# Closing the modulation sums by products with a column of ones instead of transposes and a VectorE sum

### What is the reference?

```python
c_act = jax.nn.silu(c)
cc_act = jax.nn.silu(c_ctx)
...
mod = (c_act @ mod_w[i] + mod_b[i])[:, None, :]
sh1, sc1, g1, sh2, sc2, g2 = jnp.split(mod, N_MOD, axis=-1)
h_lat = modulate(rms_norm(x, norm_mix_g[i]), sh1, sc1)
if is_attn or ctx_updated:
    mod_c = cc_act @ mod_w[i] + mod_b[i]
    csh1, csc1, cg1, csh2, csc2, cg2 = jnp.split(mod_c, N_MOD, axis=-1)
    h_ctx = modulate(rms_norm(ctx_s, norm_mix_g[i]), csh1, csc1)
...
x = x + g1 * y_lat
x = x + g2 * sq_relu_mlp(modulate(rms_norm(x, norm_mlp_g[i]), sh2, sc2), mlp_w1[i], mlp_w2[i])
```

### Which lines change?

In `pe_finish` each 128 x 128 block of the sums is now the weights of a product with one column of ones, and all results of a closing lie side by side in bank 4, one column each. In the first stage each such product is followed by a second one into the same column, which adds the part from `rows` with a column of the identity. VectorE no longer reduces 1024 columns per half: it adds the bias to the eight columns of each half, straight from PSUM. The buffers `mod_part` and `start_part` and the semaphore `mod_summed` go; the bias of the first stage is added chunk by chunk.

```diff
--- before.py
+++ after.py
@@ -144,7 +144,6 @@
         gain = sb("gain", [P, 2 * KB])
         gate_bias = sb("gate_bias", [P, KB])
         ones = sb("ones", [P, P])
-        mod_part = sb("mod_part", [P, 2, SLAB // P])
         neg_sink = sb("neg_sink", [P, HEADS])
         sm = sb("sm", [P, 2, 4])
         rs_a, rs_r = sb("rs_a", [P, 32]), sb("rs_r", [P, 32])
@@ -169,7 +168,6 @@
             w3 = sb("w3", [HID, 2, 2, 512], scope=s)
             decay = sb("decay", [P, 2, 2, 512], scope=s)
             taps = sb("taps", [P, 2, 2, 512], scope=s)
-            start_part = sb("start_part", [P, 2, 4 * SLAB // P], scope=s)
             spec = sb("spec", [P, 4, 512], scope=s)
             acc_odd = sb("acc_odd", [P, 2, SLAB], scope=s)
             rows = sb("rows", [2, SLAB], scope=s)
@@ -240,7 +238,7 @@
         start_free = [sem(f"start_free{j}") for j in range(START_RING)]
         rows_copied, start_turned, start_summed = sem("rows_copied"), sem("start_turned"), sem("start_summed")
         sq_summed, stat_summed = sem("sq_summed"), sem("stat_summed")
-        mod_cols, mod_ready, mod_summed = sem("mod_cols"), sem("mod_ready"), sem("mod_summed")
+        mod_cols, mod_ready = sem("mod_cols"), sem("mod_ready")
         started = sem("started")
         silu_exp, silu_v = sem("silu_exp"), sem("silu_v")
         squares, square_sums = sem("squares"), sem("square_sums")
@@ -379,8 +377,9 @@
             e.wait_ge(mod_ready, fin + 1)
             for h in range(n_acc):
                 for b in range(half):
-                    mm = e.transpose(ps[:, 4 + 2 * h + b // 4, (b % 4) * P:(b % 4 + 1) * P],
-                                     acc[:, h, b * P:(b + 1) * P], ident)
+                    at = h * half + b
+                    mm = e.matmul(ps[:, 4, at:at + 1], acc[:, h, b * P:(b + 1) * P], ones[:, 0:1],
+                                  start=True, stop=True)
             mm.then_inc(mod_cols, 1)
 
 
@@ -410,13 +409,9 @@
         def dve_finish(e, fin, dests):
 
             e.wait_ge(mod_cols, fin + 1)
-            for h in range(len(dests)):
-                ins = e.tensor_reduce(mod_part[:, h], ps[:, 4 + 2 * h:6 + 2 * h, :].rearrange("p a (b k) -> p (a b) k", k=P),
-                                      AX.X, ALU.add)
-            ins.then_inc(mod_summed, 1)
-            e.wait_ge(mod_summed, fin + 1)
             for h, at in enumerate(dests):
-                ins = e.tensor_tensor(mod[:, ds(at, half)], mod_part[:, h], vec("mod_b", at, half), ALU.add)
+                ins = e.tensor_tensor(mod[:, ds(at, half)], ps[:, 4, h * half:(h + 1) * half], vec("mod_b", at, half),
+                                      ALU.add)
             ins.then_inc(mod_ready, 1)
             e.wait_ge(mod_ready, fin + 2)
 
@@ -937,10 +932,11 @@
                     e.wait_ge(start_free[15 % START_RING], 2 * c + 3)
                     for w in range(2):
                         for b in range(half):
-                            e.transpose(ps[:, 4 + 2 * w + b // 4, (b % 4) * P:(b % 4 + 1) * P],
-                                        (acc, acc_odd)[par][:, w, b * P:(b + 1) * P], ident)
-                    for b in range(half):
-                        mm = e.transpose(ps[:, 0, 2 * b:2 * b + 2], rows[:, b * P:(b + 1) * P], ident[0:2, 0:2])
+                            out = ps[:, 4, w * half + b:w * half + b + 1]
+                            e.matmul(out, (acc, acc_odd)[par][:, w, b * P:(b + 1) * P], ones[:, 0:1],
+                                     start=True, stop=False)
+                            mm = e.matmul(out, rows[:, b * P:(b + 1) * P], ident[0:2, w:w + 1],
+                                          start=False, stop=True)
                     mm.then_inc(start_turned, 1)
 
             e.wait_ge(sq_summed, 10)
@@ -1418,18 +1414,12 @@
                                         sq[:, k].rearrange("p k t -> p t k"), AX.X, ALU.add).then_inc(sq_summed, 1)
 
                     e.wait_ge(start_turned, c + 1)
-                    for w in range(2):
-                        ins = e.tensor_reduce(mod_part[:, w], ps[:, 4 + 2 * w:6 + 2 * w, :].rearrange(
-                            "p a (b k) -> p (a b) k", k=P), AX.X, ALU.add)
-                    ins.then_inc(silu_v, 1)
-                    e.wait_ge(silu_v, 4 + c)
-                    e.tensor_tensor(start_part[:, :, ds(half * c, half)], mod_part[:],
-                                    ps[:, 0, 0:2 * half].rearrange("p (b w) -> p w b", w=2), ALU.add).then_inc(start_summed, 1)
+                    for w, dst in enumerate((mod, mod_ctx)):
+                        ins = e.tensor_tensor(dst[:, ds(half * c, half)], ps[:, 4, w * half:(w + 1) * half],
+                                              vec("mod_b", half * c, half), ALU.add)
+                    ins.then_inc(start_summed, 1)
             e.wait_ge(start_summed, 5)
-            for w, dst in enumerate((mod, mod_ctx)):
-                ins = e.tensor_tensor(dst[:, 0:2 * KB], start_part[:, w], vec("mod_b", 0, 2 * KB), ALU.add)
-            ins.then_inc(mod_ready, 1)
-            e.sem_inc(mod_summed, 1)
+            e.sem_inc(mod_ready, 1)
             dve_rsqrt(e, 0, ps[:, 1, :], 2 * TOK, 1.0 / D, EPS, rs_tok[:], (square_sums, 8), temps=rn)
 
             dve_rsqrt(e, 1, tap_sums[:], 32, 1.0, EPS, rs_filter[:], (rows_copied, 4))
```

### What does the profiler show before the change?

The page is one execution under the profiler, slowest core; times in us unless marked ns, Lnnn a source line. Parts: engine busy times, 40 slices in busy tenths (PEclk is TensorE's granted clock), DMA queues, the critical chain, the costliest instruction groups (busy, mean ns, idle before and its releaser), DMA issues.

```text
span 2729.2 us, 41835 instructions
## 1 busy us (share of the span) xinstructions
PE 2526.8 (93%) x13492; PEld 2111.7 (77%) x13492; DVE 1995.0 (73%) x2373; ACT 1120.9 (41%) x1494; POOL 0.2 (0%) x4
## 2 busy tenths in 40 slices
PE   7869987797999999999979999999899999999996
PEld 2338884476788888888868788787688888888885
DVE  6788758777987878878768888878675565565654
ACT  2224225643444444444434334233344444444442
POOL 0000000000000000000000000000000000000000
PEclk9989997898999999999999999999899999999998
DMA  8857843474998888888858567576556666666662
GB/s 312 301 187 264 298 159 108 139 259 165 314 311 278 283 278 279 276 283 280 274 172 280 182 226 257 167 252 201 176 181 189 187 190 185 190 186 188 189 185 92
DMA packets 441695, 608.80 MB, mean 223 GB/s; under 512 B 18363, under 2 KB 387228, under 8 KB 439580
## 3 DMA queue, kind: packets, MB, share of 16 engines
q1 hardware_dynamic: 440188, 598.53, 66.9%
q10 hardware_dynamic: 1440, 9.44, 0.9%
HBM read 597.41 MB, written 10.49 MB: 223 GB/s over the span
## 4 chain that ended last, share of the span: by engine, by line
PE 82%; DVE 11%; issue 3%; ACT 2%; DMA 2%; DVEq 0%; SPq 0%; ACTq 0%
PE ps L356 47%; PE ps L365 24%; PE ps L1114 2%; DVE w_lo L395 1%; PE ps L663 1%; PE ps L929 1%; DVE acc L407 1%; PE ps L893 1%; DMA raw<-in_mlp_w 1%; PE ps L1124 1%; DVE hm L715 1%; DVE hm L723 1%; DMA raw<-in_mod_w 1%; DVE lat L729 1%; DVE sm L1508 1%
## 5 line engine op out<-in xcount | busy, mean ns | idle before, releaser
L395 DVE TENSOR_TENSOR w_lo<-raw,w_hi 128x1024 fp32r<-128x1024 f32 x720 | 877.2, 1224 | 523.5 <-ACT w_hi L391 519.3
L391 ACT ACTIVATE w_hi<-raw 128x1024 fp32r<-128x1024 f32 x720 | 760.0, 1060 | 1056.2 <-PE ps L365 892.2
L356 PE MATMUL ps<-lat,w_hi 128*128 128x512 f32 x3200 | 839.2, 399 | 65.6 <-DVE lat L729 58.5
L356 PEld LDWEIGHTS ps<-lat,w_hi 128*128 128x128 f32 x3200 | 587.3, 192 | 177.5 <-issue 49.7
L356 PE MATMUL ps<-alt,w_hi 128*128 128x512 f32 x2688 | 698.2, 395 | 7.8 <-DVE mod L419 5.7
L356 PEld LDWEIGHTS ps<-alt,w_hi 128*128 128x128 f32 x2688 | 488.1, 190 | 96.7 <-DVE mod L419 6.0
L365 PEld LDWEIGHTS ps<-lat,w_lo 128*128 128x128 f32 x3200 | 448.7, 192 | 32.0 <-DVE w_lo L395 0.4
L365 PE MATMUL ps<-lat,w_lo 128*128 128x256 f32 x3200 | 464.1, 284 | 0.0
L365 PEld LDWEIGHTS ps<-alt,w_lo 128*128 128x128 f32 x2688 | 374.7, 191 | 25.8
L365 PE MATMUL ps<-alt,w_lo 128*128 128x256 f32 x2688 | 389.1, 283 | 0.0
L407 DVE SCALAR_TENSOR_TENSOR acc<-slab,silu,acc 128x1024 f32<-128x1024 f32 x300 | 381.4, 1279 | 5.9 <-DMA slab<-in_mod_w 2.4
(11 more groups left out here) (180 smaller groups left out, 1411.6 us busy)
## 6 DMA issues: line engine op xcount, KB each, us to landing
raw<-in_mlp_w SPq DMA_DIRECT2D x512, 512.0 KB, 3.8
slab<-in_mod_w SPq DMA_DIRECT2D x352, 512.0 KB, 6.0
raw<-in_hy_w_in SPq DMA_DIRECT2D x96, 512.0 KB, 6.3
raw<-in_attn_w_in SPq DMA_DIRECT2D x48, 512.0 KB, 6.1
raw<-in_mod_w SPq DMA_DIRECT2D x32, 512.0 KB, 7.4
raw<-in_attn_w_out SPq DMA_DIRECT2D x32, 512.0 KB, 4.8
raw<-in_hy_w_out SPq DMA_DIRECT2D x32, 512.0 KB, 6.6
spec_dram<-spec ACTq DMA_DIRECT2D x8, 1024.0 KB, 7.8
```

Source lines behind the costliest of these rows:

```text
L356: e.matmul(ps[:, bank, :], w_hi[:, n % RING, kk, fb * P:(fb + 1) * P], t[:, kb, :], start=(kb == 0), stop=False)
L391: e.activation(w_hi[:, n % RING], raw[:, n % RING], ACT.Copy).then_inc(hi_ready, 1)
L395: e.tensor_tensor(w_lo[:, n % RING], raw[:, n % RING], w_hi[:, n % RING].bitcast(F32), ALU.subtract).then_inc(split_ready, 1)
```

### How fast was the old version?

| | |
|---|---|
| median of 3 runs | 2728.9 us (2728.77 to 2733.31) |
| the profiled execution's own time | 2730.95 us |
| its span in the profile | 2729.2 us |
| TensorE matmuls | busy 2526.8 us (93%), 13492 instructions |
| VectorE | busy 1995.0 us (73%), 2373 instructions |
| ScalarE | busy 1120.9 us (41%), 1494 instructions |
| chain that ended last | TensorE 82%, VectorE 11%, issue 3%, ScalarE 2%, DMA 2% |
| mean granted TensorE clock | 0.963 of full speed |

### Did it help?

The kernel now needs 2.2% more time.

The changed kernel takes 2789.76 us (median of 4 runs, 2784.88 to 2797.22) where the kernel before takes 2728.84 us in the same comparison: 61 us more, a ratio of 1.0224 with a 95% interval of 1.0196 to 1.0252. The forecast was 16 us less. The profiled execution took 2792.26 us, with a span of 2790.5 us.

What follows compares the result with a forecast made beforehand. The prediction took the chain of waits between TensorE and VectorE at the closings as the bound. First stage 6.6 + later reductions 7 + later transposes 2.5 = 16 us saved, so 2713 us, 2704 to 2722 in 8 of 10 cases.

Steps and rivals of the forecast that it cites:

- 32 products of 0.07 to 0.12 us, 2.5 us a closing, as before: First-stage closings: 32 one-column products replace the transposes on TensorE at 0.07 to 0.12 us each, about 2.5 us, as now.
- the waits of the first stage: Chunk ends, first stage: two adds replace VectorE's reductions, saving 2.2 us at three of four chunks, 6.6 us.
- The later reductions: After queries, keys and values, attention, and in first MLP: reductions leave the chain, 8.1 us, counted as 7 us.
- 2.5 us gained on TensorE: Later closings: 160 transposes become one-column products, 0.05 us less each, at most 8 us, counted as 2.5 us.
- The case for slower: First-stage and later closings: one-column fp32 product costs 0.25 us instead of 0.12, 25 us more, kernel 2740 us; slower 0.04.

### Why the forecast of a gain was wrong

**The main cause.** The forecast was 16 us faster, 2713 us; the kernel became 61 us slower, 2789.8 against 2728.8 us. An fp32 product is two instructions on TensorE where an fp32 transpose is one, each of them costs a full load of 128 columns of weights however little it moves (in the second closing the weight loads are busy for 15.9 of 16.5 us), and while the products of the first stage run TensorE is granted 0.50 to 0.61 of its clock. A closing of the first stage went from 24 instructions and 2.6 us to 64 instructions and 16.5 us. With the change made in the first stage alone the kernel took 2781.5 us, 50 us more than before by the medians; with the change made in the later closings alone 2748.2 us, 16 us more.

**The step that failed: 32 products of 0.07 to 0.12 us, 2.5 us a closing, as before.** It missed twice in the number and once in the price.
- Number. The 16 + 16 products of a closing are 64 instructions. The profile of before could have told: the filter products at L929 are fp32 products too, 8 for each of 8 filter halves, 64 in all, and their row counts twice that many. The kernel before even has the very product of this change, 128 x 128 weights and one column of ones, for the squares of the keys: 8 products at L982 and 16 at L994 (timeline, and a stretch of it, of the kernel before).

```profile
L929 PE MATMUL ps<-taps,fwd 128*128 128x512 f32 x128 | 56.3, 592 | 0.0
...
400.82 1.84 PE L982 MATMUL ps<-ones,probs_t 128*128 128x1 f32 x16
403.38 4.37 PE L994 MATMUL ps<-ones,probs_t 128*128 128x1 f32 x32 [0.72 <-ACT probs_t L1223]
...
406.30:407.80 1.50, 1.46 (x8) 1.37 (x7) 0.00 (x0) 1.50 (x4) 0.00 (x0) 0.50 0.00 0
```

Both rows count two instructions a product. The first gives 0.23 us a product at a granted clock of 1.00; during the second the clock falls to 0.50, and its 16 products take 4.37 us, 0.27 us each. So the number, the price and the fall of the clock all stood in the trace of before.

- The transposes of the rows served both sums at once, 8 of them with two columns; the new products take each sum by itself, so the 8 became 16, and 32 instructions.
- Price. At the full clock an instruction of these alternating pairs took 0.155 us, at the low one 0.257 us. I had taken 0.07 us, the price of a transpose with two partitions. The 2-partition products cost what the 128-partition ones do (0.51 and 0.52 us for two). The Trainium skill, page TensorE: Matmul & The Clock Gate, section LDWEIGHTS (loading the stationary operand), says that a weight load's time follows its columns and not its partitions, about P / 1.2 in ns, 107 ns by that formula for 128. The trace agrees for products at the full clock that aren't paired, 0.117 us an instruction; at the low clock it shows 0.219 us, and there the measurement decides.

The Trainium skill, page FP8 and Floating Point Precision, section TensorE Precision Notes, says that a true fp32 product takes four passes through the array. The trace agrees: a 512-column fp32 product is two instructions of 0.43 us at 2.4 GHz (16 in 6.88 us), which is two cycles a column in each, four in all.

**What the low clock costs.** In the changed kernel the four closings took 62.0 us, with granted clocks of 0.50 to 0.61. Had all 256 instructions run at 0.155 us they would have taken 39.7 us; that is worked out, not run. So of the 50.2 us that the closings grew (62.0 less 11.8) some 28 come from the number and price of the instructions and some 22 from the clock. The low clock also reached the sums of squares behind the last closing: 6.49 us in place of 3.65. Together, 50.2 + 2.8 us lost and 6.6 us of VectorE's time gained make 46.4 us; the lag at the first product of the query projection is 46.8 us. That the two are so close is partly luck: the changed kernel's trace is 3.4 us behind at the start of the first closing already (52.19 against 48.76 us), where nothing of the change has run, and it wins about as much back between the closings (it is 23.9 us behind at the start of the third, where these terms, with the 3.4 us, give 26.3).

**What holds the clock down is shown only in part.** It isn't the number of short instructions or the idle time before them: with the old transposes done four times over, 64 of them took 7.2 us at a granted clock of 1.00, and that kernel lost 20 us, not 50. It isn't that only one column moves: with products that move 128 columns the clock was 0.50 to 0.52 and the kernel took 2818 us. It isn't that each product waits for the one that writes the same column: with separate columns the kernel took 2794 us. With the second products left out (the contribution of six slabs missing) three of four closings were over in 4.5 to 5.0 us, partly at the full clock, and the fourth took 7.0 us at the low one; the kernel took 2753 us. What in an fp32 product of this kind costs TensorE its clock, while the filter products with 512 columns keep it (granted clock 1.00 from 95.2 to 102.0 us in the changed kernel), is open. The Trainium skill, page TensorE: Matmul & The Clock Gate, section What's actually happening, says that the low clock is the default and that activity lifts it. Here TensorE was at work without a gap for 16 us and stayed low, while transposes issued as densely kept the full clock: being busy by the profile wasn't enough.

**What was right.** VectorE's part shrank as forecast. In the first stage TensorE's wait between the last product and its next chunk went from 2.8 to 0.6 us, 2.2 us a chunk, at three chunks. The waits for it are now 1.8 us in total where they were 8.6:

```profile
PE ps L888 <- DVE mod_ctx L1418: 1.8, 3, 0.6
```

After attention the reductions of 2.27 us gave way to adds of 0.16 us. For the waits of the first stage the mechanism was right and its size too.

**The later reductions left the chain, but most of their time was not gained.** The forecast counted 1.2, 2.37 and 2.27 us, 5.8 in all, after the queries, the keys and values, and attention. The chains show the reductions gone at all three places. Yet with the later closings alone changed the kernel won only 2.4 us from the first product of the query projection to the first MLP, and the whole change only 0.3 us (a lag of 46.8 us became 46.6). In the kernel with the later closings alone changed, the 32 product instructions after the keys and values took 7.00 us at a clock of 0.50 where 16 transposes had taken 3.56 us at 0.54, more than the 2.37 us that went.

**The later closings: 2.5 us gained on TensorE, as forecast, were a loss.** The forecast took a product to be up to 0.05 us cheaper than a transpose; no row showed that, and it came out 0.12 us dearer. 160 transposes became 320 instructions. At 0.117 us that is 37 us where 160 transposes of 0.11 us took 18; at the low clock it is 0.22 us each. In the MLP and the convolution, where TensorE is busy nearly all the time and all reductions but one in the first MLP had been off the chain, almost nothing pays for it: the kernel with only this part went from 4.8 us ahead before the first MLP to 13.1 us behind before the last one.

**The case for slower was known and priced too low.** The forecast named a product of 0.25 us in place of 0.12, for 2740 us, and gave slower a chance of 4%. Its sum was too small by its own figures: 288 products at 0.13 us more are 37 us and not 25, which gives some 2752 us. The 0.25 us are what two instructions cost at the full clock (0.23 us in the kernel before). It left out that each pair of the first stage is dearer (0.31 us a product) and the second doubling, by the clock, and gave almost no chance to a price that the trace of before shows for this very kind of product.

### What carries over to other kernels?

Before a transpose is replaced by a product in fp32, look for a product of the same shape in the trace at hand and take its price and its clock from there. Count instructions and not calls: a row of the profile that shows twice as many matmuls as the program has products tells that each is paid twice, and here a product of one column cost as much as its weight load. Work moved to TensorE to relieve VectorE pays only where VectorE stands last on the chain, here after attention and between the chunks; in stretches where TensorE is the chain every added instruction counts in full. Price such a stretch at both clocks.

### What did the runs show of the hardware that was not expected?

- After 2.3 us of idle TensorE's granted clock fell to half (1.2 in place of 2.4 GHz) no later than 3.2 us into the closings of 64 fp32 product instructions, issued without a gap, and stayed there to their ends, for 11.3 to 16.5 us; after the same idle it stayed at 1.00 through 7.2 us of 64 transposes with the same weights.
- It fell in the same way during 16 such products of the kernel before (1.00, then 0.50 from 406.3 us), and 32 unpaired product instructions ran at 0.50 for 7.0 us.
- Pairs that alternate between weights of 128 and of 2 partitions cost 0.155 us an instruction at the full clock and 0.257 at the low one; products of the first kind alone cost 0.117 and 0.219 us. The 0.04 us between them is there whether the pair accumulates or not; its cause was not tried.
- fp32 products that move 128 columns cost 0.21 us an instruction at the full clock and 0.36 at the low one, where transposes that move as many cost 0.11 us at the full clock.
